# Attention: value products between the turns of a pair's two heads, meta keys' products with all rows, reciprocal sums by one transpose

## The chip, the cores and the metric

The kernel runs on one core of a Trainium2 chip. The metric is the device time of one execution in microseconds. The kernel before took 1232.38 us (median of three runs, 1232.25 to 1235.89).

## The reference

One step of a streaming encoder with one layer: a prompt of 1024 frames (behind 16 learned meta tokens) and 8 running streams of 16 frames each. The layer projects the rows, mixes them in three groups of heads (gated linear attention, mLSTM, and attention over selected keys), projects out, and ends in a mixture of 16 experts. The change is in the third group, cut here to what it computes:

```python
iscore = jnp.einsum('bth,bths->bts', wi, jax.nn.relu(raw))      # which keys a row selects
_, sel = lax.top_k(iscore, n_sel)                               # 256 for the prompt, 36 for the samples
logits = jnp.einsum('btkgd,btnkd->btkgn', q, k_sel) * DH_C ** -0.5
logits = jnp.where(valid, logits, -jnp.inf)
p = jax.nn.softmax(logits, axis=-1)
o = jnp.einsum('btkgn,btnkd->btkgd', p, v_sel)                  # 8 query heads of 64, 2 key/value heads
```

Everything is float32. Row t of the prompt sees the keys of its own chunk of 64 and of those before, and always the 16 meta keys.

## The kernel before, in words

The program is a row of phases with a barrier between them; each phase has one instruction stream for each engine, written out by hand, and semaphores between them. There is no planner: the order on an engine is that of its loop. The attention phase is `phase_dsa`. The selection was made earlier; here it is a bias per query and key that is added to the logits, so each tile works on all its keys.

Query rows stand in tiles of 128: prompt tiles 7 to 0 and one sample tile (written NT), in the order 7, 6, 5, 4, NT, 3, 2, 1, 0. Tile t of the prompt has t + 1 blocks of 128 keys and the block of 16 meta keys. A pair is one tile with two query heads, one of each key/value head; each tile has four, so there are 36 pairs, numbered p. The two heads of a pair lie on the two halves of the array for the products.

For each pair:

- TensorE makes the logits (`logit_products`, L1661) in slabs of up to 512 keys, three slabs for tile 7, two for tiles 6 to 3, one for the rest; they go to `pL`.
- VectorE adds the bias and takes the maximum in one instruction for each slab and head (L1590, the "mask"), then the negated maximum `nmax` (L1585).
- ScalarE takes the exponential and its row sum `total` (L1616).
- TensorE turns the exponentials, one transpose for each block of keys and head (`turn`, L1680), into the two buffers `pP`, in groups of up to four blocks: three groups a head in tile 7, two in tiles 6 to 3, one in the rest. A group waits until the group two before it has been copied out.
- ScalarE copies head 0's groups to `pT` (L1631), VectorE those of head 1 (L1570). On ScalarE the exponential of the next pair's head 0 stands ahead of these copies.
- VectorE takes the reciprocal `rden` of the two row sums (L1546). TensorE spreads it over 64 partitions a head by a product with the identity (L1691) into the second half of the bank `pO`.
- TensorE makes the value products (`values`, L1709), the meta block last and with 16 rows alone; VectorE moves the reciprocals to `tm` and multiplies (L1554, L1556).

TensorE's loop for iteration p is: logits of pair p, reciprocal and values of pair p - 2, turns of both heads of pair p - 1. VectorE's is: masks and maxima of pair p, reciprocal of p - 1, output of p - 3, copies of head 1 of p - 1.

In the trace an ordinary float32 product stands as two records, a transpose as one.

Of the kernel before, what the change touches and what calls it, by code (L numbers as in the profile page):

```python
# [23 lines left out]
P = 128  # L24
# [5 lines left out]
MT = NT + 1  # L30
# [107 lines left out]
def over(ap, shape):  # L138

    return ap.broadcast_to(shape)  # L140
# [213 lines left out]
def phase_project(nc, m, d):  # L354
# [3 lines left out]
    with ExitStack() as ctx:  # L358
# [45 lines left out]
         raw_ready, relu_ready, relu_used, dve_own, round_own, conv_in, pool_own, acc_ready, silu_ready, keys_scaled, conv_out, rows_ready, rows_copied,  # L404
         trial_ready, signs_ready, act_own, f_in, par_in, m0_in, fx_ready, sp_ready, lf_ready, cum_ready, gate_ready,
         gate_turned, drop_ready, local_ready, back_ready, arg_ready, dec_ready, slb_ready, gates_ready, a_turned, aT_copied,
         z_ready, z_copied, soft_ready, keep_ready, scanned) = (sem(n) for n in (
            "ki_copied kiC_in fm_ready fm_copied tm_ready tm_copied bias_added zeroed qiz_ready "
            "raw_ready relu_ready relu_used dve_own round_own conv_in pool_own acc_ready silu_ready keys_scaled conv_out rows_ready rows_copied "
            "trial_ready signs_ready act_own f_in par_in m0_in fx_ready sp_ready lf_ready cum_ready gate_ready "  # L410
            "gate_turned drop_ready local_ready back_ready arg_ready dec_ready slb_ready gates_ready a_turned aT_copied "
            "z_ready z_copied soft_ready keep_ready scanned").split())
        spans = [(0, 512), (512, 1024), (1024, ALL)]
        i_rows = lambda h: slice(DI * h, DI * h + DI)
        QUARTER = ALL // HI
# [20 lines left out]
        with nc.Block() as block:  # L436
# [229 lines left out]
            def _(act):  # L666
# [6 lines left out]
                def token_copy(n):  # L673
                    t, g = groups[n]
                    act.wait_ge(tm_ready, n + 1)
                    if t < MT:
                        ins = nc.scalar.copy(m.tm[:, t, g * TG:(g + 1) * TG], bank["tokens", n][:, 0:TG])  # L677
                    else:
                        for c in range(3):
                            ins = nc.scalar.copy(m.tm[0:META, MT, c * TG:(c + 1) * TG], bank["tokens", n][32 * c:32 * c + META, 0:TG])  # L680
                    ins.then_inc(tm_copied, 1)
                token_copy(0)
                own = Chain(act, act_own)
                act.wait_ge(fx_ready, 1)
# [97 lines left out]
            def _(dve):  # L782
# [97 lines left out]
                    key_bias(nc, own, m, NT, src[:, 0:SK])  # L880

                V, L, tau = nc.vector, own.link, 1.0 / 16.0
                dve.wait_ge(m.normal_out, 16 * TT)
                L(V.memset(fx[:, :, :], 0.0))
                dve.wait_ge(f_in, 16)
# [531 lines left out]
def phase_dsa(nc, m, d):  # L1417
# [3 lines left out]
    with ExitStack() as ctx:  # L1421
# [11 lines left out]

        pT = [al("pT0", [P, NT + 1, 2, P]), Bump(m, "p6_", m.FMO, m.FMO + F_AQ * ALL * 4)("pT1", [P, NT + 1, 2, P])]
        pmax, nmax, total, rden = (al(n, s) for n, s in (("pmax", [P, 2, 4]), ("nmax", [P, 4]),
                                                               ("total", [P, 4]), ("rden", [P, 3, 2])))
        top, g = al("top", [P, 8]), al("g", [P, 2, 256])

        early = Bump(m, "p6_", m.HTO + 4 * D * 4, m.CO)
# [16 lines left out]
        NP = len(pairs)  # L1456
# [25 lines left out]
        with nc.Block() as block:  # L1482
# [56 lines left out]
            def _(dve):  # L1539
                own = Chain(dve, dve_own)  # L1540

                def reciprocal(p):
                    dve.wait_ge(exp_ready, 2 * p + 2)
                    if p >= 3:
                        dve.wait_ge(o_ready, p - 2)
                    nc.vector.reciprocal(rden[:, p % 3, :], total[:, 2 * (p % 2):2 * (p % 2) + 2]).then_inc(rden_ready, 1)  # L1546

                def output(p):

# [96 lines left out]
            def _(pe):  # L1646
# [36 lines left out]
                def values(p):  # L1683

                    t = tile_of(p)
                    bl = blocks(t)
                    if p >= 2:
                        pe.wait_ge(o_used, p - 1)
                    pe.wait_ge(rden_ready, p + 1)
                    for i in range(2):  # L1690
                        nc.tensor.matmul(pO[p % 2][64 * i:64 * i + 64, P:2 * P], over(rden[:, p % 3, i:i + 1], [P, 64]), cols(m, "ident"))  # L1691
                    pe.wait_ge(first_copied, copied_to[p + 1])
                    pe.wait_ge(second_copied, copied_to[p + 1])
                    outs = [pO[p % 2][64 * i:64 * i + 64, 0:P] for i in range(2)]
                    turned_p = pT[p % 2]
                    if t == NT:
                        for i in range(2):
                            nc.tensor.matmul(outs[i], m.tm[:, SAMPLE, CV + 64 * i:CV + 64 * i + 64], turned_p[:, 1, i, :],
                                             start=True, stop=False, skip_group_check=True)
                        for c in range(NSEQ):  # L1700
                            own = slice(SLEN * c, SLEN * c + SLEN)
                            for i in range(2):
                                mm = nc.tensor.matmul(outs[i][:, own], vC[:, c, 64 * i:64 * i + 64], turned_p[:, 0, i, own],
                                                      start=False, stop=c == NSEQ - 1, skip_group_check=True)
                    else:
                        for j, (a, n) in enumerate(bl):
                            for i in range(2):
                                src = m.tm[0:n, j if n == P else MT, CV + 64 * i:CV + 64 * i + 64]
                                mm = nc.tensor.matmul(outs[i], src, turned_p[0:n, j, i, :], start=j == 0, stop=j == len(bl) - 1)  # L1709
                    mm.then_inc(o_ready, 1)  # L1710

                for p in range(NP + 2):
                    if p < NP:
                        logit_products(p)
                    if p >= 2:
                        values(p - 2)
                    if 1 <= p <= NP:
                        turn(2 * p - 2)
                        turn(2 * p - 1)


# [863 lines left out]
```

## Time and profile before

| | |
|---|---|
| runs | 1232.25, 1232.38, 1235.89 us |
| profiled execution | 1232.88 us, span 1231.0 us |
| TensorE busy | 1116.2 us (91%) |
| VectorE busy | 670.2 us (54%) |
| ScalarE busy | 494.0 us (40%) |
| GpSimd busy | 403.7 us (33%) |
| mean granted clock of TensorE | 0.94 |
| attention phase | from about 505 to 685 us |

The page gives busy times over the whole span. They are means over phases with different limits, so for a change in one phase that phase's own stretch has to be looked at. Matmuls are pipelined and their ends are modelled, so their starts are the better guide: two that start 0.109 us apart have that as their cost, whatever their own length. [...]

### The profile page before, as it was taken

The page shows a single profiled execution, that of the slowest core. Times are in us where ns is not written, and L with a number is a line of the kernel's source. Part 1 is how long each engine was busy: PE and PEld are TensorE (multiplying, and loading weights), DVE is VectorE, ACT ScalarE, POOL GpSimd, SP SyncE. Part 2 cuts the span into 40 slices and gives each one's busy share as a digit, 9 for nine tenths or more (in the row PEclk, how much of TensorE's full clock was granted, in tenths as well). Part 3 has the DMA queues.
Part 4 walks back from the last instruction along what each step waited for, and adds up shares of the span by engine and source line. Part 5 has one row for each costly group of instructions (what it writes and reads, how often), then busy time and mean ns, then how long its engine had stood idle before and what let it go on. Part 6 is the DMA issues. An engine that isn't in the chain of part 4 may idle for free. (4 is left out here: it accounts for less than half of the span.)

```text
span 1231.0 us, 18203 instructions
## 1 busy us (share of the span) xinstructions
PE 1116.2 (91%) x5951; PEld 596.5 (48%) x5952; DVE 670.2 (54%) x1894; ACT 494.0 (40%) x911; POOL 403.7 (33%) x456
## 2 busy tenths in 40 slices
PE   6999999999999799799999899995499999999970
PEld 4645555555555466466676455554333333333320
DVE  5513658999999278567667332246422323323238
ACT  4423445756711322244455111121245445445327
POOL 0010101133788331487045444410213223233120
PEclk9999979999999789799999899996599999999995
DMA  9401000011111100400000443416147899796365
GB/s 352 189 20 35 1 1 1 0 35 35 35 34 38 52 2 4 172 2 2 1 3 2 167 180 120 171 68 273 53 159 209 276 289 308 214 297 198 78 171 205
DMA packets 36769, 136.96 MB, mean 111 GB/s; under 512 B 9626, under 2 KB 13258, under 8 KB 31834
## 3 DMA queue, kind: packets, MB, share of 16 engines
q1 hardware_dynamic: 29210, 108.79, 24.2%
q0 software_dynamic: 7488, 27.27, 9.5%
q8 instruction: 39, 0.64, 0.2%
q14 instruction: 32, 0.26, 0.1%
HBM read 101.24 MB, written 34.80 MB: 111 GB/s over the span
## 5 line engine op out<-in xcount | busy, mean ns | idle before, releaser
L528 PE MATMUL p<-hT,p_wfm 128*128 128x512 f32 (+1 forms) x576 | 188.7, 490 | 0.0
L2393 PE MATMUL p_G<-p_wgu,p_xT 128*64 x416 | 184.9, 597 | 0.4 <-ACT p_xT L2318 0.4
L2395 PE MATMUL p_G<-p_high_gu,p_xT 128*64 128x512 f32 x416 | 184.9, 597 | 0.0
L528 PEld LDWEIGHTS p<-hT,p_wfm 128*128 128x128 f32 x576 | 96.7, 190 | 92.8 <-issue 92.3
L2214 POOL DMA_INDIRECT sum_rows<-p_ys,p_dest_of x26 | 55.8, 2144 | 197.2 <-DVE p_ys L2255 197.2
L2328 ACT COPY p_high_gu<-p_wgu 128x1024 f32 x104 | 101.0, 1042 | 39.2 <-issue 36.8
L810 DVE TENSOR_SCALAR_CACHE_REDUCE key_bias<-p_score,p_trial 128x272 bf16<-128x272 f32 (+4 forms) x155 | 108.4, 759 | 1.1
L2393 PEld LDWEIGHTS p_G<-p_wgu,p_xT 128*64 128x64 f32 x416 | 55.0, 137 | 109.5 <-issue 109.5
L538 PE MATMUL p<-p_wtm,hT 128*128 128x399 f32 x288 | 105.5, 524 | 0.0
L2417 PE MATMUL p_Y<-p_wd,p_heT 128*64 x208 | 93.5, 592 | 3.2 <-DVE p_high_d L2271 3.2
L2419 PE MATMUL p_Y<-p_high_d,p_heT 128*64 128x512 f32 x208 | 93.6, 592 | 0.0
L769 ACT ACTIVATE key_bias<-p_late_score,p_trial 128x912 bf16<-128x912 f32 x64 | 70.4, 1100 | 49.7 <-DVE p_trial L830 49.6
L2247 DVE SCALAR_TENSOR_TENSOR p_he<-p_sg,p_gate,p_G 128x256 f32<-128x256 f32 x26 | 12.5, 480 | 130.8 <-issue 106.8
L1616 ACT ACTIVATE p_logit<-p_logit,p_nmax 128x1040 f32<-128x1040 f32 (+8 forms) x72 | 54.8, 761 | 62.6 <-DVE p_nmax L1585 62.6
L538 PEld LDWEIGHTS p<-p_wtm,hT 128*128 128x128 f32 x288 | 56.4, 200 | 45.5 <-issue 7.9
L2066 PE MATMUL p_Y<-p_w_out,tm 128*128 128x512 f32 x144 | 69.3, 605 | 0.0
L2255 DVE COPY p_ys<-p_Y 128x1024 f32<-128x1024 f32 x26 | 31.8, 1225 | 68.5 <-PE p_Y L2419 68.5
L2318 ACT COPY p_xT<-p_T 128x512 f32<-128x512 f32 x52 | 27.9, 589 | 98.3 <-PE p_T L2382 98.3
L468 POOL TENSOR_TENSOR tm<-tm,p_btm 128x399 f32<-128x399 f32 (+1 forms) x19 | 21.3, 1119 | 134.8 <-ACT tm L677 129.3
L1680 PE MATMUL p_P<-const,p_logit 128*128 128x128 f32 x368 | 54.7, 284 | 10.6 <-ACT p_pT L1631 9.9
L1590 DVE CUSTOM_DVE_ANT_0 p_logit<-p_L,key_bias 128x336 f32<-128x336 f32 (+6 forms) x120 | 57.0, 500 | 10.7 <-PE p_L L1661 6.8
L2417 PEld LDWEIGHTS p_Y<-p_wd,p_heT 128*64 128x64 f32 x208 | 28.4, 137 | 62.1 <-issue 62.1
(474 smaller groups left out, 2060.4 us busy)
## 6 DMA issues: line engine op xcount, KB each, us to landing
p_wgu<-in_w_gu SPq DMA_DIRECT2D x16, 2048.0 KB, 9.3
p_wd<-in_w_down SPq DMA_DIRECT2D x16, 1024.0 KB, 12.4
p_wfm<-in_w_fm SPq DMA_DIRECT2D x13, 512.0 KB, 3.7
p_x<-in_x SPq DMA_DIRECT2D x9, 512.0 KB, 12.1
h_rows<-p_x SPq DMA_DIRECT2D x9, 512.0 KB, 12.4
p_h<-h_rows SPq DMA_DIRECT2D x9, 512.0 KB, 3.3
h_rows<-p_h SPq DMA_DIRECT2D x9, 512.0 KB, 2.6
sum_rows<-p_h SPq DMA_DIRECT2D x9, 512.0 KB, 4.0
```

Source lines behind the costliest of these rows:

```text
L528: mm = nc.tensor.matmul(ps[3 * u + c][:, 0:b - a], w[:, u, k, :], m.hT[:, k, a:b], start=k == 0, stop=k == KD - 1)
L538: mm = nc.tensor.matmul(bank["tokens", n][:, 0:TG], m.hT[:, k, q_cols(t)], m.wtm[:, k, g * TG:(g + 1) * TG], start=k == 0, stop=k == KD - 1)
L769: nc.scalar.activation(m.bias[:, KEY_AT[t]:KEY_AT[t] + NK[t]], score_of(m, score, t, 0, NK[t]), ACT.Sign, scale=-1.0, bias=trial[:, i:i + ...
L810: return nc.vector.tensor_scalar(m.bias[:, at:at + NK[t]], score_of(m, score, t, 0, NK[t]), limit, 0.0, op, ALU.add, accum_out=cnt[:, i:i ...
L1590: nc.vector.tensor_tensor_reduce(logit[:, (2 * p + i) % 4, a:b], pL[2 * (slab[p, s] % 2) + i][:, 0:b - a], m.bias[:, KEY_AT[t] + a:KEY_AT[ ...
L2066: return nc.tensor.matmul(pY[:, b, :], y, w(k)[:, 512 * b:512 * b + 512], start=k == 0, stop=k == KD - 1)
L2214: pool.indirect_dma_start(m.sum_dram[:, :], bass.IndirectOffsetOnAxis(dest[:, u, 0:1].bitcast(U32), 0), ys[:, u, :], None, compute_op=ALU. ...
L2328: nc.scalar.copy(high_gu[:, u, k:k + 2, :], wgu[:, ds(slot, 1), k:k + 2, :].rearrange("p a k n -> p (a k) n")).then_inc(high_up, 1)
L2393: nc.tensor.matmul(pG[u][low, :], xT[:, u, k, low], wgu[:, ds(slot, 1), k, :].rearrange("p a n -> p (a n)"), start=k == 0, stop=k == KD - 1)
L2395: mm = nc.tensor.matmul(pG[u][high, :], xT[:, u, k, high], high_gu[:, u, k, :], start=k == 0, stop=k == KD - 1)
L2417: nc.tensor.matmul(pY[low, b, :], heT[:, u, k, low], wd[:, ds(slot, 1), k, part].rearrange("p a n -> p (a n)"), start=k == 0, stop=k == 1)
L2419: mm = nc.tensor.matmul(pY[high, b, :], heT[:, u, k, high], high_d[:, k, part], start=k == 0, stop=k == 1)
```

## The change

Four edits:

1. In TensorE's loop the turns of head 0 move ahead of the values; those of head 1 stay behind them.
2. The meta block's value products use all 128 rows. For this the value columns of the meta tile are zeroed over all rows in an earlier phase, by one memset of VectorE, before ScalarE writes the 16 real rows there; ScalarE waits for it.
3. The reciprocal is written 64 times side by side for each head, 128 columns in all, by reading each row sum with a stride of zero.
4. The two products that spread the reciprocals become one transpose of these 128 columns.

```diff
+                act.wait_ge(meta_zeroed, 1)
                 token_copy(0)
...
+                V.memset(m.tm[:, MT, CV:CV + P], 0.0).then_inc(meta_zeroed, 1)
                 dve.wait_ge(m.normal_out, 16 * TT)
...
-                    nc.vector.reciprocal(rden[:, p % 3, :], total[:, 2 * (p % 2):2 * (p % 2) + 2]).then_inc(rden_ready, 1)
+                    nc.vector.reciprocal(rden[:, p % 3, :].rearrange("a (h v) -> a h v", h=2),
+                                         over(total[:, 2 * (p % 2):2 * (p % 2) + 2].unsqueeze(2), [P, 2, P // 2])).then_inc(rden_ready, 1)
...
-                    for i in range(2):
-                        nc.tensor.matmul(pO[p % 2][64 * i:64 * i + 64, P:2 * P], over(rden[:, p % 3, i:i + 1], [P, 64]), cols(m, "ident"))
+                    nc.tensor.transpose(pO[p % 2][:, P:2 * P], rden[:, p % 3, :], cols(m, "ident"))
...
-                                src = m.tm[0:n, j if n == P else MT, CV + 64 * i:CV + 64 * i + 64]
-                                mm = nc.tensor.matmul(outs[i], src, turned_p[0:n, j, i, :], start=j == 0, stop=j == len(bl) - 1)
+                                src = m.tm[:, j if n == P else MT, CV + 64 * i:CV + 64 * i + 64]
+                                mm = nc.tensor.matmul(outs[i], src, turned_p[:, j, i, :], start=j == 0, stop=j == len(bl) - 1)
...
                 for p in range(NP + 2):
                     if p < NP:
                         logit_products(p)
+                    if 1 <= p <= NP:
+                        turn(2 * p - 2)
                     if p >= 2:
                         values(p - 2)
                     if 1 <= p <= NP:
-                        turn(2 * p - 2)
                         turn(2 * p - 1)
```

The changed file's lines of the attention phase are numbered two or three higher than those of the file before. On TensorE, where tile 7's pairs give way to tile 6's, the program before has this row (p_L logits, p_O reciprocals and values, p_P turns):

```order
L1691 MATMUL p_O<-const,p_rden 64x128 x2
L1709 MATMUL p_O<-p_pT_4307,tm 64x128 x18
L1680 MATMUL p_P<-const,p_logit 128x128 x18
L1661 MATMUL p_L<-fm 128x464 x2
L1661 MATMUL p_L<-fm 128x448 x2
L1691 MATMUL p_O<-const,p_rden 64x128 x2
L1709 MATMUL p_O<-p_pT_4306,tm 64x128 x18
L1680 MATMUL p_P<-const,p_logit 128x128 x18
```

At the same place the changed program has:

```order
L1664 MATMUL p_L<-fm 128x336 x2
L1683 MATMUL p_P<-const,p_logit 128x128 x9
L1693 MATMUL p_O<-const,p_rden 128x128
L1711 MATMUL p_O<-p_pT_4309,tm 64x128 x18
L1683 MATMUL p_P<-const,p_logit 128x128 x9
L1664 MATMUL p_L<-fm 128x464 x2
L1664 MATMUL p_L<-fm 128x448 x2
L1683 MATMUL p_P<-const,p_logit 128x128 x9
L1693 MATMUL p_O<-const,p_rden 128x128
```

The eighteen turns of a pair are now nine and nine, with the reciprocal's single transpose and the values between them. The first nine follow the logits directly.

On VectorE, in tile 0, the program before has, from one pair's masks to its copy of head 1's turns:

```order
L1590 ISA p_logit,p_pmax<-p_L,key_bias 128x144
L1590 ISA p_pmax 128x1
L1585 TENSOR_SCALAR p_nmax<-p_pmax 128x1
L1546 RECIPROCAL p_rden<-p_total 128x2
L1554 COPY tm<-p_O 128x128
L1556 TENSOR_TENSOR tm<-p_O,tm 128x128
L1570 COPY p_pT_4307<-p_P 128x2x128
```

and the changed one:

```order
L1593 ISA p_logit,p_pmax<-p_L,key_bias 128x144
L1593 ISA p_pmax 128x1
L1588 TENSOR_SCALAR p_nmax<-p_pmax 128x1
L1548 RECIPROCAL p_rden<-p_total 128x128
L1557 COPY tm<-p_O 128x128
L1559 TENSOR_TENSOR tm<-p_O,tm 128x128
L1573 COPY p_pT_4309<-p_P 128x2x128
```

Nothing moves there; the reciprocal has 128 columns in place of 2.

## Rows read from the trace of the kernel before

**Rows 1.** Windows: us, then busy us (count) by engine, PEclk, DMA share, GB/s

```profile
519.18:544.21 25.03, 23.45 (x208) 15.29 (x206) 15.99 (x61) 11.03 (x21) 21.23 (x49) 1.00 0.08 32
544.21:563.99 19.78, 18.35 (x186) 13.15 (x184) 14.66 (x51) 9.80 (x18) 16.68 (x40) 1.00 0.01 2
563.99:588.12 24.13, 22.26 (x230) 16.17 (x226) 17.96 (x68) 11.89 (x24) 15.09 (x29) 1.00 0.01 2
588.12:609.78 21.66, 20.00 (x224) 14.60 (x224) 16.14 (x69) 10.61 (x24) 0.00 (x0) 1.00 0.01 2
609.78:627.74 17.96, 17.57 (x294) 13.53 (x286) 9.47 (x41) 6.41 (x22) 0.00 (x0) 1.00 0.01 2
627.74:645.39 17.65, 15.85 (x198) 11.57 (x196) 13.81 (x68) 11.58 (x27) 13.77 (x12) 1.00 0.01 2
645.39:659.65 14.26, 13.76 (x142) 9.43 (x138) 10.91 (x41) 7.81 (x21) 13.63 (x13) 1.00 0.01 2
659.65:670.91 11.26, 11.26 (x118) 7.74 (x114) 9.18 (x41) 6.42 (x21) 4.57 (x4) 1.00 0.00 0
670.91:678.03 7.12, 7.12 (x74) 4.66 (x70) 5.69 (x31) 4.06 (x17) 0.00 (x0) 1.00 0.01 3
520.00:680.00 160.00, 150.68 (x1654) 106.94 (x1653) 114.82 (x474) 80.82 (x196) 84.23 (x142) 1.00 0.01 5
```

**Rows 2.** Timeline of VectorE, tile 0: start us, us, engine, line, operation, [idle before]

```profile
675.97 0.31 DVE L1590 CUSTOM_DVE_ANT_0 p_logit<-p_L,key_bias 128x144 f32<-128x144 f32 x1
...
676.80 0.17 DVE L1546 RECIPROCAL p_rden<-p_total 128x2 f32<-128x2 f32 x1
676.90 0.29 DVE L1554 COPY tm<-p_O 128x128 f32<-128x128 f32 x1
...
678.03 0.31 DVE L1590 CUSTOM_DVE_ANT_0 p_logit<-p_L,key_bias 128x144 f32<-128x144 f32 x1
```

**Rows 3.** Timeline of TensorE, a pair of tile 6

```profile
547.23 1.09 PE L1680 MATMUL p_P<-const,p_logit 128*128 128x128 f32 x8
548.71 1.07 PE L1680 MATMUL p_P<-const,p_logit 128*128 128x128 f32 x8 [0.38 <-ACT p_pT L1631]
```

**Rows 4.** Timeline of TensorE's weight loads, a pair of tile 7

```profile
526.82 0.89 PEld L1661 LDWEIGHTS p_L<-fm 64*128 64x128 f32 x7
...
529.77 1.78 PEld L1709 LDWEIGHTS p_O<-p_pT,tm 128*64 128x64 f32 x32
...
532.09 0.64 PEld L1680 LDWEIGHTS p_P<-const,p_logit 128*128 128x128 f32 x6 [0.17 <-issue]
533.26 0.75 PEld L1680 LDWEIGHTS p_P<-const,p_logit 128*128 128x128 f32 x6 [0.53 <-ACT p_pT L1631]
```

**Rows 5.** Timeline of ScalarE, the same pair

```profile
530.53 1.16 ACT L1616 ACTIVATE p_logit<-p_logit,p_nmax 128x1040 f32<-128x1040 f32 x1 [3.69 <-DVE p_nmax L1585]
```

**Rows 6.** Timeline of TensorE and of ScalarE while the pipeline fills

```profile
512.31 0.87 PE L1680 MATMUL p_P<-const,p_logit 128*128 128x128 f32 x6
514.90 2.66 PE L1680 MATMUL p_P<-const,p_logit 128*128 128x128 f32 x12 [1.72 <-ACT p_pT L1631]
...
513.23 1.16 ACT L1616 ACTIVATE p_logit<-p_logit,p_nmax 128x1040 f32<-128x1040 f32 x1 [0.98 <-DVE p_nmax L1585]
...
514.39 0.84 ACT L1631 COPY p_pT<-p_P 128x384 f32<-128x384 f32 x2
```

**Rows 7.** Two lines' instructions: count, ns min/median/max, first and last start, forms

```profile
L1546 DVE RECIPROCAL p_rden<-p_total x36: 154/166/168, 513.9 to 680.2; 128x2 f32<-128x2 f32 x36
L1885 DVE RECIPROCAL p_s<-p_s x2: 453/604/754, 827.4 to 852.9; 128x96 f32<-128x96 f32 x1, 128x48 f32<-128x48 f32 x1
```

**Rows 8.** Timeline of VectorE and of ScalarE, start of the phase with the memset

```profile
82.87 0.19 DVE L887 TENSOR_TENSOR p_fx<-tm,p_bf 128x32 f32<-128x32 f32 x1 [9.84 <-POOL tm L468]
...
78.47 1.47 ACT L680 COPY tm<-p_g 16x399 f32<-16x399 f32 x3 [11.74 <-PE p_g L542]
```

**Rows 9.** Windows by engine after the pause of rows 6, columns as in rows 1

```profile
514.00:517.50 3.50, 2.52 (x14) 1.71 (x14) 1.17 (x3) 2.86 (x7) 2.93 (x8) 0.74 1.06 447
517.50:520.00 2.50, 2.47 (x10) 1.41 (x10) 1.39 (x5) 0.00 (x0) 2.27 (x4) 0.67 1.01 433
```

More of the change, by code:

```diff
@@ L406, in phase_project @@
          gate_turned, drop_ready, local_ready, back_ready, arg_ready, dec_ready, slb_ready, gates_ready, a_turned, aT_copied,
-         z_ready, z_copied, soft_ready, keep_ready, scanned) = (sem(n) for n in (
+         z_ready, z_copied, soft_ready, keep_ready, scanned, meta_zeroed) = (sem(n) for n in (
             "ki_copied kiC_in fm_ready fm_copied tm_ready tm_copied bias_added zeroed qiz_ready "
@@ L411, in phase_project @@
             "gate_turned drop_ready local_ready back_ready arg_ready dec_ready slb_ready gates_ready a_turned aT_copied "
-            "z_ready z_copied soft_ready keep_ready scanned").split())
+            "z_ready z_copied soft_ready keep_ready scanned meta_zeroed").split())
         spans = [(0, 512), (512, 1024), (1024, ALL)]
@@ L1435, in phase_dsa @@
         pmax, nmax, total, rden = (al(n, s) for n, s in (("pmax", [P, 2, 4]), ("nmax", [P, 4]),
-                                                               ("total", [P, 4]), ("rden", [P, 3, 2])))
+                                                               ("total", [P, 4]), ("rden", [P, 3, P])))
         top, g = al("top", [P, 8]), al("g", [P, 2, 256])
```

## Prediction

> **What bounds the kernel now.** I read first the windows by stretch, one for each attention tile [rows 1]. Between 520 and 680 us TensorE is busy 150.68 of 160 us at full granted clock, VectorE 114.82, ScalarE 80.82. By these sums TensorE is the bound and VectorE has 45 us to spare. Tile by tile it looks different: per pair of heads VectorE is busy 14.66/3 = 4.89 us of 6.59 in tile 6, but 9.18/4 = 2.30 of 2.82 in tile 1 and 5.69/3 = 1.90 of 2.37 in tile 0 [rows 1]. The timeline of VectorE in tile 0 shows what is behind this: from one pair's first mask (675.97) to the next one's (678.03) each instruction starts where the one before ends, with no idle time noted [rows 2]. There TensorE and VectorE are both full, with a period of 2.06 us.
>
> Then TensorE's own timeline. In tile 6 the eight turns of the first head (547.23) are followed by a gap of 0.38 us, released by ScalarE's copy of the turned block, and only then come the other head's eight [rows 3]. The weight loads of tile 7 show the same and the price of a step: 32 loads in 1.78 us, two at a time, so a step is (1.78 - 0.14)/15 = 0.109 us; the change of the array's shape from 16x64 to 128x128 stands as 0.17 us of "issue" before the first load, and the turns then wait 0.53 us for ScalarE [rows 4].
>
> **The change, part by part.**
>
> *Value products between the two heads' turns.* TensorE's row of work for a pair becomes logits, turns of head 0, the reciprocal's transpose, values, turns of head 1. In tiles 6 to 3 each head has two blocks of turns and there are two buffers, so head 1's first turn waits for the copy of head 0's. The second eight turns began 1.48 us after the first eight, where 8 steps need 0.87: 0.6 us lost [rows 3]. The values now stand there and cover it. That is about 0.6 us a pair for TensorE in the 16 to 17 pairs of tiles 6, 5, 4 and 3, some 10 us.
>
> *Tile 7 goes the other way.* It has three blocks a head and still two buffers, so head 0's third block waits for ScalarE's copy of its first, and on ScalarE that copy is queued behind the next pair's exponential, which waits for VectorE's masks of logits that were only just made. While the pipeline fills there is one pair that has this very order already (turns straight after logits): six turns at 512.31, then nothing until 514.90, with the exponential of 1.16 us at 513.23 ahead of the copy [rows 6]. Today's cover, the values between logits and turns (steps for 2.0 us in tile 7), is what the change takes away. Counted from the start of tile 7's logits (526.82): head 0's maximum is there after 3.7 us, when the exponential starts (530.53); it takes 1.16 [rows 5]; copy 0.48 (three blocks of 128 columns are copied in 0.84 for two [rows 6], the first about half of it and a little), so the third block comes at 5.4. It and the transpose take 0.4; change of shape and 18 steps of values 2.1; change and head 1's first block 0.5; its copy by VectorE, which the last block's buffer waits for, 1.0; the last turns and the change to logits 0.4. Together 9.8. The second pair is 10.0 to the masks of tile 6, whose first slab is longer, and the third 8.9, as tile 6's shorter logits bring head 0's maximum 0.9 us sooner (an estimate: three masks fewer ahead of it, two of them longer). In sum 28.7 us against 25.03 for these three pairs [rows 1]: +3.7. Bounds: 0 if the exponential comes early enough after all, and 3 x 1.9 = 5.7 if the whole stall seen at 513 is added each time.
>
> *Reciprocal sums as one transpose.* Two small products of two passes, side by side, are two steps; one transpose is one. TensorE saves 0.109 us a pair, 36 x 0.109 = 3.9 us at most. But the transpose needs the reciprocal spread over 128 columns, and VectorE now computes it 128 times a row in place of 2. The trace has reciprocals of 2 elements (166 ns), 48 (453) and 96 (754) [rows 7]: (754 - 453)/48 = 6.27 ns an element, and 166 - 2 x 6.27 = 153 ns fixed. So 128 take 153 + 803 = 956 ns, 0.79 us more each, 36 x 0.79 = 28.4 us more on VectorE. The bounds are the slope from 2 to 48 (6.24) and from 48 to 96 (6.27): nothing cheaper shows. [...]
>
> *Meta keys with all 128 rows.* Same columns, same steps. The shape 16x64 goes, and two changes of shape with it (values to meta, meta to turns), but the split brings two (turns to values, values to turns): four a pair before, four after. [...] Counting only the removed shape would give a gain of 32 pairs x 0.17 = 5.4 us; counting both sides gives zero. I cost it at nothing, between -5.4 and +5.4, since no row shows the step from turns to values.
>
> *The memset of the values' pad rows.* It stands at the head of the phase where VectorE then idles 9.84 us before 82.87, and ScalarE's copy that waits for it starts at 78.47 [rows 8]. Nothing.
>
> **The sum.** Where VectorE bounds, a pair takes its busy time, some 0.2 us of handovers (the small gaps between one instruction's end and the next one's start [rows 2]), and 0.79. Tile 6: 4.89 + 0.28 + 0.79 = 5.96, three pairs 18.0 against 19.78, -1.8. Tile 5: 17.96/4 = 4.49, so 5.53, 22.1 against 24.13, -2.0. Tile 4: 16.14/4, so 5.08, 20.3 against 21.66, -1.3. Sample tile: VectorE needs only 9.47/4 + 1.0 = 3.4, TensorE stays the bound; its first pair still turns tile 4 and saves 0.6, all save the step: -0.9. Tile 3: 13.81/4 = 3.45, with the late copies 4.5, 18.0 against 17.65, +0.4. Tile 2: 10.91/4 + 0.99 = 3.72, 14.9 against 14.26, +0.6. Tile 1: 2.30 + 0.99 = 3.29, 13.2 against 11.26, +1.9. Tile 0: 2.89, 8.7 against 7.12, +1.5 (all spans [rows 1]). At the end the last value product waits behind two reciprocals, partly hidden: 0.4, from 0 to 1.6. Tile 7: +3.7. Sum: -6.0 + 4.8 + 3.7 = +2.5 us.
>
> To this comes the clock. After the stall at 513 the granted clock was 0.74 from 514 to 517.5 and 0.67 from 517.5 to 520 [rows 9]: 0.26 x 3.5 + 0.33 x 2.5 = 1.7 us of full speed lost. The new order repeats a stall of 1.9 us three times in tile 7, and in tiles 1 and 0 TensorE idles a third of the time. I take one such fall, +1.7, of 0 to 3. After 690 us the phases follow one another, TensorE first, and pass on what is lost. The profiled execution took 1232.88 us (span 1231.0), so 1232.88 + 4.2 = 1237.1; the median of the runs is 0.5 below, hence 1236.6.
>
> **Rivals.**
> 1. *VectorE hides its 28 us, as the sums suggest.* Then only TensorE's gains stay: 16 pairs by 0.7 us and 15 by 0.1, less 3.7 for tile 7: -9, 1223.5 us. For it: 45 us of VectorE idle [rows 1]. Against: in tiles 0 to 2 none of that idle time lies where the reciprocal stands [rows 2]. Chance 0.10, with all else that ends over 3.7 us faster.
> 2. *Near balance.* The sum of +2.5 without a fall of the clock, or tile 7 dearer by less than 3.7 because its stall is partly there already: from -3.7 to +3.7, mostly 1232 to 1235.5. Chance 0.35.
> 3. *The clock falls at each stall of tile 7 and in tiles 1 and 0,* where TensorE is busy only two thirds: 2.5 + 3 x 1.7 + 3 = +10.6, 1243 us. It decides from the second fall on. For it: [rows 6, 9]; against: the clock held at 1.00 through every stall of 0.6 us [rows 1]. Chance 0.15.
> 4. *Mine,* one or two falls: +3.7 to +7, chance 0.40.
> That the change does not do what it says is ruled out by the program's order: transpose and split are there in each pair.
>
> Within 0.3% is 3.7 us, about what a measurement of this kernel tells from no change. Faster 0.10, same 0.35, slower 0.55. The range leaves out most of rival 1 and the end of rival 3: 1229.5 to 1243.5.
>
> **What would show it.** The reciprocal's row: 36 of about 956 ns. VectorE's timeline in tile 0 without a gap, period 2.85; tile 1 3.3, tile 2 3.7. TensorE's wait for ScalarE in head 1's turns gone in tiles 6 to 3, and one of 1.5 to 2 us in head 0's turns of tile 7, three times. Tile 6 near 6.0 us a pair: if it is 5.8, VectorE was hidden there. The forecast is wrong if a spread reciprocal costs under 0.5 us, if tile 7's period stays under 9 us, or if turns to values needs more than 0.2 us of issue.

## The result: 0.33% faster, and the profile after

Twenty runs of the changed kernel have a median of 1228.65 us (1224.08 to 1237.02), twenty of the kernel before beside them 1233.12 us (1231.08 to 1236.06). The ratio is 0.9967, with a 95% interval of 0.9957 to 0.9977: faster by 4.5 us, where the prediction had 4.2 us slower. The time lies below its whole range. The profiled execution took 1229.04 us. The head of its page:

```profile
span 1227.2 us, 17989 instructions
PE 1109.9 (90%) x5843; PEld 594.2 (48%) x5844; DVE 691.2 (56%) x1895; ACT 490.5 (40%) x911; POOL 402.5 (33%) x456
```

TensorE is busy 6.3 us less than before, VectorE 21.0 us more. The windows of the changed kernel, cut as in [rows 1] at the first mask of each tile (us, busy us and count of TensorE, its weight loads, VectorE, ScalarE and GpSimd, granted clock as a share of full speed, DMA share, GB/s), from tile 7 to three pairs of tile 0:

```profile
517.02:547.38 30.36, 23.64 (x199) 16.60 (x197) 17.88 (x61) 10.67 (x21) 25.70 (x59) 0.94 0.07 30
547.38:564.85 17.47, 17.47 (x177) 12.93 (x175) 16.59 (x52) 9.45 (x18) 14.84 (x34) 1.00 0.01 2
564.85:586.39 21.54, 21.25 (x218) 15.85 (x214) 20.36 (x69) 11.43 (x24) 12.09 (x24) 1.00 0.01 2
586.39:605.38 18.99, 18.78 (x211) 14.28 (x212) 18.30 (x70) 10.14 (x24) 0.00 (x0) 1.00 0.01 2
605.38:622.63 17.25, 17.25 (x282) 13.11 (x274) 12.15 (x42) 7.80 (x23) 0.00 (x0) 1.00 0.01 2
622.63:639.39 16.76, 15.24 (x183) 11.11 (x180) 16.06 (x67) 9.83 (x26) 14.40 (x13) 1.00 0.01 1
639.39:653.18 13.79, 13.74 (x131) 9.45 (x131) 13.17 (x42) 7.42 (x21) 13.16 (x12) 1.00 0.01 2
653.18:664.92 11.74, 11.11 (x102) 7.38 (x101) 11.33 (x41) 6.08 (x20) 4.46 (x4) 1.00 0.01 1
664.92:672.56 7.64, 6.84 (x61) 4.41 (x60) 7.33 (x32) 3.62 (x15) 0.00 (x0) 1.00 0.01 3
```

Length of each window less that of before, beside the forecast:

| tile | before | after | measured | forecast |
|---|---|---|---|---|
| 7, three pairs | 25.03 | 30.36 | +5.33 | +3.7, and 1.7 for one fall of the clock |
| 6, three pairs | 19.78 | 17.47 | -2.31 | -1.8 |
| 5 | 24.13 | 21.54 | -2.59 | -2.0 |
| 4 | 21.66 | 18.99 | -2.67 | -1.3 |
| sample | 17.96 | 17.25 | -0.71 | -0.9 |
| 3 | 17.65 | 16.76 | -0.89 | +0.4 |
| 2 | 14.26 | 13.79 | -0.47 | +0.6 |
| 1 | 11.26 | 11.74 | +0.48 | +1.9 |
| 0, three pairs | 7.12 | 7.64 | +0.52 | +1.5 |
| end | 7.86 | 8.09 | +0.23 | +0.4 |
| sum | | | -3.1 | +4.2 |

So the miss between the two sums, 7.3 us, lies in this phase, and tile 7 has no part in it: tiles 6 to 4 account for 2.5 us of it, tiles 3 to 0 for 4.8. Outside the phase the two profiled executions differ by -2.1 us ahead of it and +1.4 behind it. The phase began between 504.1 and 506.9 us in all twelve traces, so I give that no cause, and read below only what lies inside the phase.

What the profile shows of each step: the reciprocal stands as 36 instructions of 953 ns in the median (956 were forecast).

```profile
L1548 DVE RECIPROCAL p_rden<-p_total x36: 940/953/954, 511.7 to 675.1; 128x128 f32<-128x128 f32 x36
```

Tile 7 has its stall, three times. TensorE (upper four) and ScalarE (lower two) at the last of the three (start, us, engine, line, operation, idle before and what released it):

```profile
537.41 0.87 PE L1683 MATMUL p_P<-const,p_logit 128*128 128x128 f32 x6
540.12 0.56 PE L1683 MATMUL p_P<-const,p_logit 128*128 128x128 f32 x3 [1.84 <-ACT p_pT L1634]
...
540.83 3.68 PE L1711 MATMUL p_O<-p_pT,tm 128*64 128x128 f32 x36
544.44 0.87 PE L1683 MATMUL p_P<-const,p_logit 128*128 128x128 f32 x6
...
538.56 1.05 ACT L1619 ACTIVATE p_logit<-p_logit,p_nmax 128x912 f32<-128x912 f32 x1 [5.11 <-DVE p_nmax L1588]
...
539.61 0.84 ACT L1634 COPY p_pT<-p_P 128x384 f32<-128x384 f32 x2
```

Six turns of head 0 are made by 538.28. The third block waits for a copy (539.61) that stands on ScalarE behind the exponential of 538.56, and that one waited for VectorE's maximum. The first two stalls are of 1.71 us. After the third the granted clock is 0.50 from 540.5 to 543.9, and the 36 value records take 3.68 us, where at full clock they take 2.19 (two pairs earlier).

The surprise is at the other end, in tile 0. VectorE of the changed kernel, one pair:

```profile
670.47 0.30 DVE L1593 CUSTOM_DVE_ANT_0 p_logit<-p_L,key_bias 128x144 f32<-128x144 f32 x1
...
670.89 0.95 DVE L1548 RECIPROCAL p_rden<-p_total 128x128 f32<-128x128 f32 x1
671.76 0.23 DVE L1557 COPY tm<-p_O 128x128 f32<-128x128 f32 x1
672.02 0.29 DVE L1559 TENSOR_TENSOR tm<-p_O,tm 128x128 f32<-128x128 f32 x1
672.23 0.41 DVE L1573 COPY p_pT<-p_P 128x256 f32<-128x256 f32 x1
672.56 0.30 DVE L1593 CUSTOM_DVE_ANT_0 p_logit<-p_L,key_bias 128x144 f32<-128x144 f32 x1
```

and the kernel before: the copy of the turns one pair earlier, then the rest of [rows 2], with TensorE's side of it:

```profile
675.48 0.42 DVE L1570 COPY p_pT<-p_P 128x256 f32<-128x256 f32 x1 [0.38 <-PE p_P L1680]
...
677.23 0.29 DVE L1556 TENSOR_TENSOR tm<-p_O,tm 128x128 f32<-128x128 f32 x1
677.55 0.42 DVE L1570 COPY p_pT<-p_P 128x256 f32<-128x256 f32 x1
...
676.79 0.66 PE L1680 MATMUL p_P<-const,p_logit 128*128 128x128 f32 x4
677.37 0.52 PE L1661 MATMUL p_L<-fm 64*128 64x144 f32 x4
```

Compare the starts. From the reciprocal to the multiply it took 0.43 us before and takes 1.13, so the spread reciprocal really costs 0.70. But from the multiply to the turns' copy it took 0.32 and takes 0.21; from that copy to the next mask 0.48 and 0.33. In sum 0.26 us came back, and the period grew from 2.06 to 2.50, by 0.44. In the kernel before, the copy started at 677.55, just after TensorE's last turns (ended 677.45), and the mask at 678.03, just after the logits (ended 677.89). VectorE waited in both places for TensorE, but so shortly that each record began within 0.06 us of the end of the one before, and no idle time was noted. One pair earlier the same wait was long enough to be noted: 0.38 us ahead of 675.48, ended by TensorE's turns. [rows 2] begins just behind it.

### The profile page after: what moved, and what is told of

Its sections match the earlier page's. It is cut to its first block and busy times, and to the rows that moved or that the text cites. A ratio compares the mean times of both kernels' runs of the same rounds, so it can differ in the third digit from the quotient of the medians.

```text
span 1227.2 us, 17989 instructions
## 1 busy us (share of the span) xinstructions
PE 1109.9 (90%) x5843; PEld 594.2 (48%) x5844; DVE 691.2 (56%) x1895; ACT 490.5 (40%) x911; POOL 402.5 (33%) x456
## 3 DMA queue, kind: packets, MB, share of 16 engines
q1 hardware_dynamic: 29210, 108.79, 24.3%
## 5 line engine op out<-in xcount | busy, mean ns | idle before, releaser
L2258 DVE COPY p_ys<-p_Y 128x1024 f32<-128x1024 f32 x26 | 31.8, 1224 | 68.5 <-PE p_Y L2422 68.5
L1683 PE MATMUL p_P<-const,p_logit 128*128 128x128 f32 x368 | 58.6, 288 | 10.4 <-ACT p_pT L1634 9.1
```

The lines of the kernel that those rows point to most:

```text
L1683: mm = nc.tensor.transpose(pP[n % 2][0:rows, j, :], logit[:, g % 4, a:a + rows], cols(m, "ident"))
```

## The experiments

Attention phase: from the first mask to the first instruction of the next phase on TensorE; 179.3 us in the kernel before and 176.1 in the changed one, each in its one profiled execution. Ratios are to the kernel before, run on the same chip; the experiments ran on three chips, on which the kernel before took 1232.74, 1232.5 and 1231.65 us.

### Each part by itself

**The split alone**: the kernel before with only this.

```diff
+                    if 1 <= p <= NP:
+                        turn(2 * p - 2)
                     if p >= 2:
                         values(p - 2)
                     if 1 <= p <= NP:
-                        turn(2 * p - 2)
                         turn(2 * p - 1)
```

> The split of the turns alone; reciprocal narrow, meta block with 16 rows. Theory A (each of the four edits has its own price; a change of the array's shape costs TensorE 0.15 to 0.2 us, and an uncovered wait is what it looks like): the turns' wait for the copies goes, 0.55 to 0.6 us in 16 to 17 pairs, but the row of a pair now has five changes of shape in place of four, 0.15 us in 32 pairs, and tile 7 costs 3.7 us more plus one fall of the clock: -9.5 + 3 + 5, within 2 us of the kernel before, 1231 to 1234 us. VectorE's periods in tiles 1 and 0 stay at or a little over 2.63 and 2.06 us. Theory B (the gain comes from the split alone, changes of shape cost nothing): 1227 us or less.

Measured: 1231.52 us, ratio 0.9987 (0.9974 to 1.0), within the 1231 to 1234 expected and not clearly told apart from the kernel before. Phase 180.4 us, with half clock at a stall in tile 7 (from 532.3, second pair 11.6 us) and again from 624.5 to 631.3. Tiles 5 and 4 fall from 24.1 to 22.1 and from 21.7 to 19.8, about 0.5 us a pair: cover of 0.6 less one more change of shape (0.14 to 0.17 us in the weight loads and starts below). Tile 0's last period rises from 2.06 to 2.14.

**The spread reciprocal and its transpose alone**, in the old order:

```diff
-                    nc.vector.reciprocal(rden[:, p % 3, :], total[:, 2 * (p % 2):2 * (p % 2) + 2]).then_inc(rden_ready, 1)
+                    nc.vector.reciprocal(rden[:, p % 3, :].rearrange("a (h v) -> a h v", h=2),
+                                         over(total[:, 2 * (p % 2):2 * (p % 2) + 2].unsqueeze(2), [P, 2, P // 2])).then_inc(rden_ready, 1)
...
-                    for i in range(2):
-                        nc.tensor.matmul(pO[p % 2][64 * i:64 * i + 64, P:2 * P], over(rden[:, p % 3, i:i + 1], [P, 64]), cols(m, "ident"))
+                    nc.tensor.transpose(pO[p % 2][:, P:2 * P], rden[:, p % 3, :], cols(m, "ident"))
```

> The spread reciprocal and its transpose alone, in the old order. Theory A (VectorE's small handovers shrink when nothing has to be waited for, so that 0.79 us more of reciprocal lengthen a pair of tile 0 by 0.45): tile 0 at 2.5, tile 1 at 2.9, tile 2 at 3.3 us a pair, some +3 us, less a step of 0.11 us where TensorE bounds, -2: 1233 to 1235 us. My model of the prediction (0.79 in full on top of VectorE's time): tile 0 at 2.85, tile 1 at 3.3, tile 2 at 3.7, 1236 us or more. Theory C (the transpose is the source of the gain, VectorE hides all): 1229 us.

Measured: 1236.72 us, ratio 1.0031 (1.0021 to 1.0042). Tile 0 has 2.50 us a pair and tile 1 2.90, the very periods of the changed kernel: they are VectorE's and not TensorE's, and 0.79 us more work cost 0.44 there. In tiles 7 to 4 it costs nearly nothing (24.3 us in tile 5 against 24.1). The periods are those of theory A (2.5, 2.9, 3.3). The time is not: it lies above A's 1233 to 1235 and would have fitted the prediction's own model, "1236 or more". Theory A had left out the end of the phase, where from the last mask to the next phase it takes 9.1 us for 7.9; the whole phase takes 182.9.

**The meta keys with all rows alone**:

```diff
-                                src = m.tm[0:n, j if n == P else MT, CV + 64 * i:CV + 64 * i + 64]
-                                mm = nc.tensor.matmul(outs[i], src, turned_p[0:n, j, i, :], start=j == 0, stop=j == len(bl) - 1)
+                                src = m.tm[:, j if n == P else MT, CV + 64 * i:CV + 64 * i + 64]
+                                mm = nc.tensor.matmul(outs[i], src, turned_p[:, j, i, :], start=j == 0, stop=j == len(bl) - 1)
```

(and the memset).

> The meta block's products with all 128 rows alone, with the memset, in the old order. Theory A: the row of a pair loses one change of shape (values to meta and meta to turns become values to turns), 0.15 us in the 32 prompt pairs, 3 to 5 us: 1228.5 to 1230 us; in tile 0 less, as VectorE is nearly full there. The prediction's view (nothing to gain from it by itself): within 1.5 us of the kernel before.

Measured: 1227.26 us, ratio 0.9951 (0.9935 to 0.9968): 5.5 us faster than the kernel before beside it (1232.74), more than the 3 to 5 expected, and the largest gain of the three parts. Phase 173.7 us, 5.6 less. Most prompt pairs are 0.14 to 0.15 us shorter: tile 0's last 1.92 for 2.06, tile 5 23.54 for 24.13. Since VectorE's work is the same and the period of tile 0 still falls, it was TensorE that set it; TensorE is busy through all three periods of tile 0, 6.69 of 6.69 us. TensorE's weight loads in tile 0, first the kernel before and then this one:

```profile
676.02 0.23 PEld L1709 LDWEIGHTS p_O<-p_pT,tm 128*64 128x64 f32 x4
676.42 0.19 PEld L1709 LDWEIGHTS p_O<-p_pT,tm 16*64 16x64 f32 x4 [0.17 <-issue]
676.79 0.42 PEld L1680 LDWEIGHTS p_P<-const,p_logit 128*128 128x128 f32 x4 [0.17 <-issue]
677.37 0.30 PEld L1661 LDWEIGHTS p_L<-fm 64*128 64x128 f32 x4 [0.17 <-issue]
```

```profile
669.62 0.45 PEld L1711 LDWEIGHTS p_O<-p_pT,tm 128*64 128x64 f32 x8
670.24 0.42 PEld L1682 LDWEIGHTS p_P<-const,p_logit 128*128 128x128 f32 x4 [0.17 <-issue]
670.83 0.30 PEld L1663 LDWEIGHTS p_L<-fm 64*128 64x128 f32 x4 [0.17 <-issue]
671.27 0.20 PEld L1693 LDWEIGHTS p_O<-const,p_rden 128*64 128x64 f32 x4
```

Three noted gaps have become two. From the first value load to the first turn it took 0.77 us and takes 0.62: the 0.15 us of a pair.

**Split and meta rows, with the old reciprocal and its two products**, that is, the changed kernel without edits 3 and 4 (the diff of the second experiment, backwards):

> The changed kernel with the narrow reciprocal and the two small products put back: split and meta edit alone. Theory A: VectorE is free again, tile 0 back to 2.0 to 2.1, tile 1 to 2.55 to 2.65, tile 3 under 4.0 us a pair, TensorE one step of 0.11 us more a pair; about 3 us faster than the changed kernel, 1225 to 1227 us. Theory C (the transpose is the source of the gain): slower than the changed kernel, 1231 us or more.

Measured: 1226.08 us, ratio 0.9946 (0.9926 to 0.9965), phase 170.4 us; its median is 2.6 us below the changed kernel's. Its weight loads in tile 0:

```profile
669.82 0.30 PEld L1663 LDWEIGHTS p_L<-fm 64*128 64x128 f32 x4 [0.17 <-issue]
670.27 0.20 PEld L1682 LDWEIGHTS p_P<-const,p_logit 128*128 128x128 f32 x2
670.64 0.20 PEld L1693 LDWEIGHTS p_O<-const,p_rden 128*64 128x64 f32 x4 [0.17 <-issue]
670.80 0.47 PEld L1711 LDWEIGHTS p_O<-p_pT,tm 128*64 128x64 f32 x8
671.45 0.20 PEld L1682 LDWEIGHTS p_P<-const,p_logit 128*128 128x128 f32 x2 [0.17 <-issue]
```

The last pair takes 1.99 us, 0.07 more than with the meta rows alone. By the starts: the turns, now in two pieces, take 0.37 + about 0.36 us for 0.59, so one more change of shape is about 0.14; but the values begin 0.16 us behind the reciprocal's products, for 0.27 to 0.29, which gives most of it back. This is not so everywhere: see the mixed order below for what the split costs in other tiles. Against the changed kernel: tiles 6 and 5 are equal within 0.3 us (17.79 for three pairs, 21.52), tile 4 and the sample tile are 0.3 and 0.4 longer here, and tiles 3, 1 and 0 are 1.0, 0.75 and 1.0 shorter, the end 1.3. So the spread reciprocal is hidden in tiles 6 to 4 and paid for at the end. This rests on the periods: the intervals of the two kernels' ratios overlap. Tile 7's pairs take 9.94, 10.12 and 9.00 us at full clock. Of the 5.7 us between the two phases, 2.7 are falls of the clock, which this profiled execution has not: its filling pair takes 7.50 us for 8.72, its third of tile 7 9.00 for 10.50.

### Where VectorE's floor is

**The changed kernel with the reciprocal computed twice**, the first result being overwritten by the second:

```diff
+                    own.link(nc.vector.reciprocal(rden[:, p % 3, :].rearrange("a (h v) -> a h v", h=2),
+                                         over(total[:, 2 * (p % 2):2 * (p % 2) + 2].unsqueeze(2), [P, 2, P // 2])))
                     nc.vector.reciprocal(rden[:, p % 3, :].rearrange("a (h v) -> a h v", h=2),
                                          over(total[:, 2 * (p % 2):2 * (p % 2) + 2].unsqueeze(2), [P, 2, P // 2])).then_inc(rden_ready, 1)
```

> The changed kernel with the spread reciprocal computed twice, one after the other. Theory A (VectorE bounds tiles 3 to 0 of the changed kernel, TensorE tile 6, and 5 and 4 lie near both): 0.95 us and a semaphore's 0.05 to 0.1 more in each pair of tiles 3 to 0, so 3.5 us a pair in tile 0, 3.9 in tile 1; in tile 6 less, 0.5 to 0.7; in tile 7 nothing. About +27 us, 1255 us. If VectorE did not bound the small tiles of the changed kernel, a part of it stays hidden there, tile 0 under 3.2.

Measured: 1253.56 us, ratio 1.0173 (1.0156 to 1.019). VectorE in tile 0:

```profile
690.82 0.95 DVE L1548 RECIPROCAL p_rden<-p_total 128x128 f32<-128x128 f32 x1
691.81 0.95 DVE L1550 RECIPROCAL p_rden<-p_total 128x128 f32<-128x128 f32 x1
692.68 0.23 DVE L1559 COPY tm<-p_O 128x128 f32<-128x128 f32 x1
```

That is 24.9 us more than the changed kernel, where about 27 were expected. The second costs 0.99 us of VectorE's time (start to start: the 0.95 of one reciprocal and 0.04 until the second starts, where 0.05 to 0.1 had been expected). With it every prompt tile behind tile 7 is VectorE's: it is busy 96 to 97% of each, TensorE 65 to 95%. The period less 0.99 is then VectorE's floor in the changed kernel:

| us a pair, tile | 6 | 5 | 4 | 3 | 2 | 1 | 0 |
|---|---|---|---|---|---|---|---|
| my floor | 5.96 | 5.53 | 5.08 | 4.5 | 3.72 | 3.29 | 2.89 |
| doubled, less 0.99 | 5.50 | 5.10 | 4.70 | 4.30 | 3.30 | 2.90 | 2.50 |
| changed kernel | 5.8 | 5.4 | 4.70 | 4.30 | 3.3 | 2.90 | 2.50 |

My floor is some 0.4 us too high (0.2 in tile 3). In tiles 6 and 5 the changed kernel stays above the measured floor, with TensorE busy 17.47 of 17.47 us and 21.25 of 21.54: there the reciprocal is hidden. From tile 4 on its periods are the floor itself (the sample tile apart).

### Tile 7's stall

**Split and meta rows (the fourth kernel), and on ScalarE the copies of tile 7's pairs ahead of the next exponentials**:

```diff
+                    early = p and n_groups(tile_of(p - 1)) == 3
+                    if early:
+                        copies(2 * p - 2)
                     for i in range(2):
                         if p < NP:
                             exponent(2 * p + i)
-                        if p and i == 0:
+                        if p and i == 0 and not early:
                             copies(2 * p - 2)
```

> Split and meta edit with the narrow reciprocal, and on ScalarE, while tile 7's turns are made, the copies of head 0 ahead of the next pair's exponential. If the stall in head 0's turns of tile 7 comes from that queue: TensorE's wait of 1.8 to 2 us there falls to 0.5 or less, the three pairs of tile 7 take 8.0 to 8.6 us in place of 9.9, 10.1 and 9.0, no fall of the clock while they run, 4 to 5 us faster than the same kernel with the old queue: 1221 to 1223 us. If the stall has another cause (VectorE's maxima, the buffers): no change, 1226 us.

Measured: 1217.57 us, ratio 0.9881 (0.9866 to 0.9895), phase 164.7 us. TensorE and ScalarE in a pair of tile 7:

```profile
532.73 0.88 PE L1685 MATMUL p_P<-const,p_logit 128*128 128x128 f32 x6
533.91 0.55 PE L1685 MATMUL p_P<-const,p_logit 128*128 128x128 f32 x3 [0.30 <-ACT p_pT L1633]
...
533.37 0.86 ACT L1633 COPY p_pT<-p_P 128x384 f32<-128x384 f32 x2 [3.57 <-PE p_P L1685]
534.49 0.48 ACT L1633 COPY p_pT<-p_P 128x384 f32<-128x384 f32 x1 [0.26 <-PE p_P L1685]
534.86 1.07 ACT L1618 ACTIVATE p_logit<-p_logit,p_nmax 128x912 f32<-128x912 f32 x1
```

The copies come first and 0.30 us of the stall is left. The three pairs take 8.53, 8.70 and 7.46 us, for 9.94, 10.12 and 9.00: 4.4 us less. The pair that fills the pipeline gains too, as its stall of 1.71 us falls to 0.24: it makes 1.5 us that the expectation had not counted. The phases differ by 5.7 us, the times by 8, and 1217.57 lies below the 1221 to 1223 expected; where the other 2 us come from is open.

**The changed kernel with this edit alone**:

> The changed kernel, spread reciprocal and all, with nothing but ScalarE's queue changed while tile 7's turns are made. If the queue is the cause in the changed kernel too: its three pairs of tile 7 fall from 9.8, 10.0 and 10.5 us to 8.4 to 8.7 and 7.4, the fall of the clock at 540 us goes, 5 to 6 us faster than the changed kernel, 1222 to 1224 us; tiles 6 to 0 as in the changed kernel. If VectorE's longer reciprocal is the cause there: 1228 us.

Measured: 1220.84 us, ratio 0.9902 (0.9887 to 0.9918). The four periods of tile 7 are 6.28, 8.42, 8.60 and 7.35, for 8.72, 9.83, 10.02 and 10.50: 8.4 us shorter; all tiles from 5 on are as in the changed kernel within 0.1 us. The median is 7.8 us below the changed kernel's, where 5 to 6 were expected: the filling pair's 2.4 us had been left out. Of the 8.4 us, 2.7 are the falls of the clock at 513.2 and 540.5 that do not come here, by the difference to the same two periods of the fourth kernel.

### Versions that beat both kernels

**The split only where a head has two groups of turns**, on top of the meta rows:

```diff
+                    split = 1 <= p <= NP and n_groups(tile_of(p - 1)) == 2
+                    if split:
+                        turn(2 * p - 2)
                     if p >= 2:
                         values(p - 2)
                     if 1 <= p <= NP:
-                        turn(2 * p - 2)
+                        if not split:
+                            turn(2 * p - 2)
                         turn(2 * p - 1)
```

> Narrow reciprocal with the two small products, meta block with all rows, and the split of the turns only where a head has two blocks of turns (tiles 6 to 3). If the split helps by the wait that it covers and elsewhere only costs its change of shape: tile 7 as with the meta edit alone (25.7 us from the second to the fifth pair's masks), tiles 5 and 4 as with split and meta edit (21.5 and 19.3), tiles 2 to 0 as with the meta edit alone; no fall of the clock in tile 7. Attention phase 167 us against 170.4 with the split everywhere, 1222 to 1224 us. If instead the split everywhere was what made those tiles fast, as fast as with split and meta edit, 1226 us.

Measured: 1220.75 us, ratio 0.9907 (0.9893 to 0.9921), a little below the 1222 to 1224 expected; phase 166.6 us. Tile 7 has its old order's 8.70 and 8.67 us, tiles 5 and 4 the split's 21.52 and 19.25, tile 0 the unsplit 1.92. The pairs of the sample tile and of tile 2 behind each one's first are 0.15 us shorter than with the split everywhere (3.88, 4.04, 3.70 for 4.03, 4.19, 3.85, and 3.36, 3.13, 2.93 for 3.51, 3.28, 3.08). That is the price of the split's change of shape where it covers no wait and TensorE is full.

**The same with the reciprocal of two elements, spread by a copy of VectorE, and the transpose**:

```diff
+                    own.link(nc.vector.reciprocal(rdn2[:, p % 3, :], total[:, 2 * (p % 2):2 * (p % 2) + 2]))
+                    nc.vector.tensor_copy(rden[:, p % 3, :].rearrange("a (h v) -> a h v", h=2),
+                                          over(rdn2[:, p % 3, :].unsqueeze(2), [P, 2, P // 2])).then_inc(rden_ready, 1)
```

> The kernel of the mixed order, with the narrow reciprocal followed by a copy of VectorE that spreads it over 128 columns, and the one transpose in place of the two small products. The copy has to cost about 0.2 to 0.25 us where the spread reciprocal cost 0.79 more. TensorE saves one step of 0.11 us; where a transpose stands between products of another shape it may cost a change of shape (logits to transpose, transpose to values: 0.15 us) that the two small products did not, in the 20 pairs without the split. So: tiles 6 to 3 0.1 us a pair faster or equal, the rest 0.0 to 0.1 slower; within 2 us of the mixed order. If the transpose in itself is cheap everywhere: 3 us faster.

Measured: 1218.88 us, ratio 0.9925 (0.9899 to 0.9951). Four of its seven runs take 1218.3 to 1218.9 us and three 1224.0 to 1229.4, so the interval is wide and overlaps that of the kernel without it: undecided. Tile 6's pairs are 0.11 us shorter, which is the step that the transpose saves; tiles 3, 2 and 1 are 1.0, 0.85 and 0.75 us longer, where 0.0 to 0.1 a pair was expected. The spreading copy shows why:

```profile
L1549 DVE COPY p_rden<-p_rdn x36: 226/227/1346, 511.6 to 666.9; 128x128 f32<-128x128 f32 x36
```

It takes 0.23 us in the median, as expected, but 1.35 and 1.11 us twice in tile 3. All 13 that take over 0.3 us run while GpSimd works; the 16 during which GpSimd stands still take 226 to 229 ns.

**Meta rows, split in tiles 7 to 3, and ScalarE's copies first in tile 7** (against the mixed order; ScalarE's edit is that of the eighth kernel):

```diff
-                    split = 1 <= p <= NP and n_groups(tile_of(p - 1)) == 2
+                    split = 1 <= p <= NP and n_groups(tile_of(p - 1)) >= 2
```

> Narrow reciprocal, meta block with all rows, the split in tiles 7 to 3 only, and on ScalarE the copies of head 0 ahead of the exponential while tile 7's turns are made. By the sum of the runs so far: tile 7 as with the changed queue (8.5, 8.7, 7.5 us), tiles 6 to 3 as before it, tiles 2 to 0 0.45, 0.3 and 0 to 0.1 us less as in the old order with the meta edit; attention phase 163 us, 1215.5 to 1217.5 us. If the gains do not add: 1217.6 or more.

Measured: 1217.0 us, ratio 0.9883 (0.9867 to 0.9899), within the 1215.5 to 1217.5 expected, phase 164.3 us, as low as the eighth kernel's 1217.57 and not told apart from it. Both beat the kernel before by 15 us and the changed one by some 11. The unsplit order gains 0.45 us each in the sample tile and tile 2, 0.3 in tile 1, and loses 0.5 in tile 3, one period of which is 4.77 for 4.08.

## Why the prediction was wrong, step by step

**Its first reading was wrong: "There TensorE and VectorE are both full."** From a row of starts without gaps in tile 0 [rows 2] I took VectorE's busy time and handovers as its floor and added 0.79 ("Where VectorE bounds, a pair takes its busy time, some 0.2 us of handovers ..., and 0.79"). That the records touch does not show that none of them waited. VectorE waited twice a pair for TensorE, by the starts 0.11 us ahead of the turns' copy and 0.15 ahead of the mask. From the start of TensorE's logits to the mask it is 0.66 us here, and 0.66 and 0.65 in the last two periods of the kernel with meta rows alone, though these are 2.27 and 1.92 us: the mask follows the logits. Without these waits its starts add up to about 2.50 - 0.70 = 1.80 us a pair, an estimate, under TensorE's 2.06; the kernel with meta rows alone does run a pair in 1.92 with the same VectorE work, and has one multiply and copy where nothing had to be waited for, 0.21 us apart:

```profile
670.83 0.29 DVE L1558 TENSOR_TENSOR tm<-p_O,tm 128x128 f32<-128x128 f32 x1
671.04 0.41 DVE L1572 COPY p_pT<-p_P 128x256 f32<-128x256 f32 x1
```

The doubled reciprocal and the spread one by itself both show the same floor of 2.50 with the spread reciprocal in it. The terms of tiles 3 to 0, +4.4 in sum, measured -0.4, and tile 4's, -1.3, measured -2.7. In tiles 6 and 5 the floor of 5.96 and 5.53 was no bound at all: TensorE's 5.8 and 5.4 decided there. The sign that I had named, a timeline of VectorE in tile 0 without a gap, did come, with a period of 2.50 in place of 2.85.

**The term "I cost it at nothing" held for the two edits together, but hid two prices.** Each change of shape costs about 0.15 us where TensorE is full. The meta edit takes one away, which alone gives 5.5 us, close to what the prediction had as "counting only the removed shape"; of this 4.5 us stand in the periods. The split brings one, 0.15 us a pair in the sample tile and tile 2. With both, the periods of tile 2 behind its first are 3.51, 3.28 and 3.08 for 3.51, 3.28 and 3.07 before. A net gain is left only in the first two pairs of tile 1 and in tile 0, 0.07 to 0.23 us each and 0.8 us in all. In tile 6 the sum closes for the first two of the three pairs: 0.15 from the meta rows, 0.42 from the split (0.57 of cover less 0.15) and 0.11 for the step are 0.68, and 6.68 and 6.47 became 6.00 and 5.79. The third gave 0.95, since the kernel before waited 0.66 us for ScalarE's copy there and not 0.38. What TensorE does in a change of shape no run shows; by the weight loads shown above it takes 0.17 us of "issue", by the starts 0.14 to 0.15 us.

**Right: the reciprocal's price** (953 ns, 956 forecast), **the wait in head 1's turns** (tile 6 at 5.8 us a pair, which the prediction itself named as the sign that VectorE is hidden there), **and tile 7.** Its periods of 9.8, 10.0 and 8.9 were measured as 9.83 and 10.02, and the third as 9.00 in the fourth kernel; in the changed kernel it is 10.50 since the clock fell, once, with 1.5 us for the 1.7 that I took. That it fell just once in tile 7 I can't explain: in the fourth kernel's profiled execution it did not fall there at all. The cause of the stall is shown and not only argued: with ScalarE's order turned it shrinks to 0.30 us. What I did not see is that this turn would have avoided the stall.

**Rival 1 had the sign and most of the mechanism.** VectorE's 28 us are mostly hidden, wholly in tiles 6 and 5, and 0.35 of 0.79 in a pair of tile 0. Its price of 1223.5 was too low, as the reciprocal is not free (2.9 us in tiles 3 to 0 against the fourth kernel, and more at the end) and tile 7 lost 5.3 and not 3.7. I gave it 0.10 because of [rows 2], the reading that failed. Rival 2 ended at 3.7 us faster, and the measured 4.5 lies just beyond it. Rival 3 fell too: the clock stayed at 1.00 in tiles 1 and 0 and fell at one of three stalls. It stood at 0.50 again only from 677.1 to 687.3, while the pipeline emptied, as in the kernel before from 683.0 to 693.2.

By parts, against the kernel before: split -1.2 us (with tile 7's loss inside it, and an interval that reaches zero), meta rows -5.5, spread reciprocal with transpose +4.0, split and meta rows -6.7 (not told apart from meta rows alone).

## What to carry to other kernels

Records that touch on an engine do not make it the bound: compare each start with the end of what releases it on the other engine, and if the other engine is also full with the same period, only one of them need be the floor. Put a price on each change of an array's shape for itself, and try edits of one diff apart: here one part gained 5.5 us and another lost 4.0. When products are moved away from in front of a wait, look at the queue of the engine that ends the wait: the order there can often be turned as well, and was worth 7.8 us here, with 2.7 us of falls of the clock that did not come in that profiled execution.

## What the runs showed of the hardware

**A VectorE copy is shorter behind a long reciprocal.** The same copy from `pO` follows a reciprocal of 2 columns in the kernel before (`L1554`), and one of 128 in the kernel with the spread reciprocal alone (`L1555`) and in the changed one (`L1557`; grouped by line and shape: busy, mean ns of one, idle before):

```profile
L1554 DVE COPY tm<-p_O 128x128 f32<-128x128 f32 x36 | 10.5, 290 | 1.4 <-PE p_O L1709 1.1 <-issue 0.3
```

```profile
L1555 DVE COPY tm<-p_O 128x128 f32<-128x128 f32 x36 | 8.4, 232 | 1.3 <-PE p_O L1709 1.3
```

```profile
L1557 DVE COPY tm<-p_O 128x128 f32<-128x128 f32 x36 | 8.4, 233 | 1.1 <-PE p_O L1711 1.1
```

It is no waiting for TensorE: in all four kernels with the long reciprocal 33 of the 36 copies take 226 to 231 ns, and in the seven with the short one alone 33 take 290 to 293, in tiles with much slack and with none. So of the spread reciprocal's 0.79 us more, 0.06 come back in the copy.

**Neighbours on VectorE overlap by up to 0.09 us, and not everywhere.** In the changed kernel the mask at 672.56 starts 0.08 us before the copy ahead of it ends (672.23 + 0.41). The copy from `pO` starts 0.08 us before the end of the reciprocal ahead of it in 33 of the 36 pairs (671.76 for 670.89 + 0.95). The multiply, which reads what this copy has written, starts 0.03 us behind its end (672.02 for 671.76 + 0.23).

**A copy on VectorE can take six times as long while GpSimd works.** The spreading copy of 128x128 took 226 to 229 ns in all 16 cases in which GpSimd stood, and up to 1346 ns beside it. The reciprocal of the same size took 940 to 954 ns throughout the changed kernel. What the two engines share in the copy no run here tests.

**The clock fell beside some stalls of the same length and not beside others.** Beside stalls that ended at 540.1 (1.84 us, changed kernel), at 532.8 (1.71 us, split alone) and at 533.0 (1.71 us, doubled reciprocal) TensorE's clock went to 0.50 for 3.4 us. The falls began at 540.5, 532.3 and 533.0: once 0.4 us behind the stall's end, once 0.5 ahead of it, once with it. In the kernel with split and meta rows neither the three stalls of tile 7 (1.71, 1.72 and 1.83 us) nor that of the filling pair (1.71) had one beside it. With the split alone the clock also stood at 0.50 from 624.5 to 631.3, behind a stretch in which TensorE was busy without a gap (6.70 of 6.70 us from 617.8). What decides it I could not settle, nor does a run show that the stalls bring it on. One such fall in tile 7 cost the changed kernel 1.5 us (10.50 for 9.00).
